# A two-layer hybrid network on one core: the first six expert chunks issued by ScalarE's DMA queue

## The diff under test

`load_chunk` becomes a function of the engine that issues. ScalarE issues chunk 0 after head 3 of the attention, chunk 1 after its last head, chunks 2, 3 and 4 behind `oT_ps`, and chunk 5 between its two square roots of the first norm, each behind the wait that SyncE had for it. SyncE keeps chunk 6 and all later ones.

```diff
+        def load_chunk(eng, l, n):
+            if n >= PLACES:
+                eng.wait_ge(chunk_used, LAYER_CHUNKS * l + n - PLACES + 1)
...
+            eng.dma_start(at.rearrange("p (e n) -> p e n", e=PER_QUAD), src.rearrange("e p n -> p e n")).then_inc(ld, 16)
         @block.sync
...
             for n in range(6 * KD, LATE):
                 load_ada(n)
 
-            sp.wait_ge(conv_ps, 2 * CT)
-            load_chunk(0, 0)
-            sp.wait_ge(conv_ps, 3 * CT)
-            load_chunk(0, 1)
-            sp.wait_ge(oT_ps, 1)
-            for n in (2, 3, 4):
-                load_chunk(0, n)
-            sp.wait_ge(y_ps, 4)
-            load_chunk(0, 5)
             sp.wait_ge(x_ready, 2)
-            load_chunk(0, 6)
+            load_chunk(sp, 0, 6)
             sp.wait_ge(third_ps, LATE_M)
             for n in range(7, LAYER_CHUNKS):
-                load_chunk(0, n)
+                load_chunk(sp, 0, n)
...
         @block.scalar
...
                     act.activation(ada_buf(n), ada_buf(n), ACT.Copy, scale=c_silu[:, n % KD:n % KD + 1]).then_inc(ada_scaled, 1)
-            norm_rstd(0)
+                if h == CT - 1:
+                    act.wait_ge(conv_ps, 2 * CT)
+                    load_chunk(act, 0, 0)
+            act.wait_ge(conv_ps, 3 * CT)
+            load_chunk(act, 0, 1)
+            act.wait_ge(oT_ps, 1)
+            for n in (2, 3, 4):
+                load_chunk(act, 0, n)
+            norm_rstd(0, 0)
+            act.wait_ge(y_ps, 4)
+            load_chunk(act, 0, 5)
+            norm_rstd(0, 1)
```

More of the change, by code:

```diff
@@ L472, in build @@
         SMALL_LOADS = 5 + 4 * SUBLAYERS
+        def load_chunk(eng, l, n):
+            if n >= PLACES:
+                eng.wait_ge(chunk_used, LAYER_CHUNKS * l + n - PLACES + 1)
+            i, r = n // CHUNKS, n % CHUNKS
+            dst, ld, _ = chunk(l, n)
+            src = (wg_d, wu_d, wd_d)[r // 2][EXPERTS * l + PER_QUAD * i:EXPERTS * l + PER_QUAD * (i + 1),
+                                             :, D * (r % 2):D * (r % 2 + 1)]
+            at = PLACE_ORDER[l][n % PLACES]
+            if at == SPLIT_PLACE:
+                eng.dma_start(M[:, 5120:8192].rearrange("p (e n) -> p e n", e=3), src[0:3].rearrange("e p n -> p e n"))\
+                  .then_inc(ld, 16)
+                eng.dma_start(dst[3], src[3]).then_inc(ld, 16)
+                return
+            at = W[:, 4096 * at:4096 * (at + 1)] if at < 6 else (M[:, 12288:16384], M[:, 8192:12288])[at - 6]
+            eng.dma_start(at.rearrange("p (e n) -> p e n", e=PER_QUAD), src.rearrange("e p n -> p e n")).then_inc(ld, 16)
         @block.sync
@@ L490, in load_ln @@
                 sp.dma_start(ln_b[:, :], lnb_d[s].partition_broadcast(P)).then_inc(ln_ld, 16)
[L492 to L507, removed]
             def load_router(l):
@@ L637, in _ @@
             sp.wait_ge(w_lo_ready, RET_PARTS)
-            load_chunk(1, 0)
+            load_chunk(sp, 1, 0)
             load_part(RAW_PARTS + 2)
@@ L642, in _ @@
             sp.wait_ge(ret_ps, 2 * RET_CHUNKS)
-            load_chunk(1, 1)
+            load_chunk(sp, 1, 1)
             load_part(RAW_PARTS + 4)
             sp.wait_ge(ada_used, BLOCKS)
-            load_chunk(1, 2)
+            load_chunk(sp, 1, 2)
             sp.wait_ge(ryT_ps, RH)
-            load_chunk(1, 3)
+            load_chunk(sp, 1, 3)
             sp.wait_ge(y_ps, 8)
@@ L652, in _ @@
                     sp.wait_ge(third_ps, THIRDS)
-                load_chunk(1, n)
+                load_chunk(sp, 1, n)
             load_ln(3)
@@ L681, in h_banks, with norm_rstd @@
                     ins.then_inc(hT_odd, 1)
[L683 to L686, removed]
+            def norm_rstd(s, t):
+                act.wait_ge(var_ready, 2 * s + t + 1)
+                act.activation(rstd[:, t:t + 1], rvar[:, t:t + 1], ACT.Sqrt).then_inc(rstd_made, 1)
             def router(l):
@@ L827, in _ @@
             experts(0)
-            norm_rstd(1)
+            for t in range(TT):
+                norm_rstd(1, t)
             h_banks(2)
@@ L884, in _ @@
                     turned_y(n)
-            norm_rstd(2)
+            for t in range(TT):
+                norm_rstd(2, t)
             h_banks(3)
@@ L890, in _ @@
             experts(1)
-            norm_rstd(3)
+            for t in range(TT):
+                norm_rstd(3, t)
         @block.tensor
```

## What the kernel has to compute

```python
for l in range(DEPTH):
    shift, scale, gate = adaln(c, ada_mix_w[l], ada_mix_b[l])     # silu(c) @ w + b, w is 1024 x 3072
    h = modulate(x, shift, scale)
    y = ab_mixer(h, ...) if l % 2 == 0 else retention_mixer(h, ...)
    x = layer_norm(ALPHA * x + (1.0 + gate) * y, ln_mix_g[l], ln_mix_b[l])
    shift, scale, gate = adaln(c, ada_ffn_w[l], ada_ffn_b[l])
    h = modulate(x, shift, scale)
    y = hier_moe(h, ...)                                          # 32 experts, top 2 in one group
    x = layer_norm(ALPHA * x + (1.0 + gate) * y, ln_ffn_g[l], ln_ffn_b[l])

def expert_step(acc, params):                                     # over all 32 experts
    wg, wu, wd, cw = params
    y = (jax.nn.silu(hf @ wg) * (hf @ wu)) @ wd                   # 1024 x 256, 1024 x 256, 256 x 1024
    return acc + cw[:, None] * y, None
```

## Baseline

| | |
|---|---|
| median of three runs | 903.29 us (900.76 to 906.18) |
| the profiled execution | 900.81 us, span 899.0 us |
| busy share of the span | PE 83%, PEld 57%, VectorE 45%, ScalarE 22%, GpSimd 13% |
| moved by DMA | 307.71 MB, 342 GB/s over the span |
| chain that ended last | PE 41%, DMA 30%, VectorE 15%, issue 5% |

### Its profile

The page is one execution under the profiler, slowest core; times in us unless marked ns, Lnnn a source line. Parts: engine busy times, 40 slices in busy tenths (PEclk is TensorE's granted clock), DMA queues, the critical chain, the costliest instruction groups (busy, mean ns, idle before and its releaser), DMA issues.

```text
span 899.0 us, 11515 instructions
## 1 busy us (share of the span) xinstructions
PE 749.9 (83%) x4840; PEld 513.4 (57%) x4840; DVE 406.9 (45%) x704; ACT 200.0 (22%) x373; POOL 114.6 (13%) x52
## 2 busy tenths in 40 slices
PE   1399889689998777886987999989879999878883
PEld 1177664366665445533666788868666666545531
DVE  4857988831110011005695977886661111011005
ACT  0025341121111011102223344644222111001100
POOL 1000231020000000031487600000020000000030
PEclk9599999879999999998998999999979999989988
DMA  9989788999999999998694798678498999999994
GB/s 330 363 326 323 246 274 304 386 409 409 409 408 410 409 409 409 409 409 312 215 329 140 278 338 291 237 276 328 143 411 312 409 409 409 408 409 409 409 409 168
DMA packets 94239, 307.71 MB, mean 342 GB/s; under 512 B 10821, under 2 KB 11878, under 8 KB 94058
## 3 DMA queue, kind: packets, MB, share of 16 engines
q1 hardware_dynamic: 91872, 306.85, 89.5%
q10 hardware_dynamic: 2314, 0.10, 0.2%
HBM read 305.89 MB, written 1.05 MB: 341 GB/s over the span
## 4 chain that ended last, share of the span: by engine, by line
PE 41%; DMA 30%; DVE 15%; issue 5%; SPq 3%; POOL 3%; ACT 2%; DVEq 0%; ACTq 0%; POOLq 0%
DMA W<-in_moe_w_up 13%; PE PS L964 8%; PE PS L999 8%; DMA W<-in_moe_w_down 5%; DMA M<-in_ada_mix_w 4%; PE PS L1036 4%; DVE M L1390 4%; PE PS L974 3%; DMA M<-in_moe_w_up 3%; PE PS L1272 2%; PE PS L1274 2%; PE PS L1273 2%; SPq L507 2%; DMA gates<-in_moe_w_up 2%; PE PS L1328 2%
## 5 line engine op out<-in xcount | busy, mean ns | idle before, releaser
L964 PEld LDWEIGHTS PS<-M,x 128*128 128x128 f32 x512 | 123.2, 335 | 9.0 <-issue 6.4
L964 PE MATMUL PS<-M,x 128*128 128x128 f32 x512 | 126.2, 408 | 2.3 <-DVE M L1563 2.3
L1588 DVE TENSOR_TENSOR M<-M,PS 128x256 f32<-128x256 f32 x16 | 9.7, 607 | 229.0 <-ACT M L708 229.0
L999 PE MATMUL PS<-W,M 128*32 128x256 f32 x1344 | 86.5, 405 | 22.9 <-DMA W<-in_moe_w_up 12.1
L999 PEld LDWEIGHTS PS<-W,M 128*32 128x32 f32 x1344 | 46.7, 116 | 64.0 <-issue 27.4
L1348 DVE TENSOR_TENSOR w_lo<-W,w_hi 128x2048 fp32r<-128x2048 f32 x25 | 66.8, 2674 | 21.9 <-ACT w_hi L822 21.8
L1272 PE MATMUL PS<-w_hi,h_hi 128*128 128x512 f32 x176 | 70.6, 401 | 6.2 <-DVE w_lo L1348 6.2
L700 ACT ACTIVATE M<-PS,mod_c 128x128 f32<-128x128 f32 x128 | 48.2, 457 | 104.1 <-PE PS L964 104.1
L1390 DVE SCALAR_TENSOR_TENSOR M<-M,c_silu 128x1024 f32<-128x1024 f32 x49 | 62.9, 1283 | 16.8 <-DMA M<-in_ada_mix_w 11.5
L1274 PE MATMUL PS<-w_hi,h_lo 128*128 128x512 f32 x176 | 69.2, 393 | 0.0
L1273 PE MATMUL PS<-w_lo,h_hi 128*128 128x512 f32 x176 | 69.1, 393 | 0.0
(11 more groups left out here) (278 smaller groups left out, 1067.7 us busy)
## 6 DMA issues: line engine op xcount, KB each, us to landing
W<-in_moe_w_down SPq DMA_DIRECT2D x24, 2048.0 KB, 23.9
W<-in_moe_w_gate SPq DMA_DIRECT2D x21, 2048.0 KB, 23.6
W<-in_moe_w_up SPq DMA_DIRECT2D x21, 2048.0 KB, 23.7
W<-in_ret_w_in SPq DMA_DIRECT2D x24, 1024.0 KB, 6.5
M<-in_ada_mix_w SPq DMA_DIRECT2D x40, 512.0 KB, 5.0
M<-in_moe_w_gate SPq DMA_DIRECT2D x8, 2048.0 KB, 21.9
M<-in_ada_ffn_w SPq DMA_DIRECT2D x24, 512.0 KB, 5.3
M<-in_moe_w_up SPq DMA_DIRECT2D x6, 2048.0 KB, 23.8
```

Source lines behind the costliest of these rows:

```text
L964: ins = pe.matmul(o, xk[:, t, k, :], sel[b][:, t].rearrange("p e s -> p (e s)"), start=(t == 0), stop=(t == TT - 1))
L999: ins = pe.matmul(PS[SLOTS * e:SLOTS * (e + 1), GU, FE * u:FE * (u + 1)], xselT[:, k, SLOTS * e:SLOTS * (e + 1)], w[e][:, FE * kk:FE * (kk ...
```

## On the chip

Run time went up by 0.96%.

The changed kernel takes 913.91 us (median of four runs, 911.46 to 918.13) against 904.20 us for the kernel before in the same runs: 9.7 us more, a ratio of 1.0096 with a 95% interval of 1.0065 to 1.0128. The work and the bytes are the same; 12.6 MB of them now go by ScalarE's queue, q10.

A forecast was written before the change was run, and what follows sets the result against it. The prediction took the DMA engines' saturated chunk stream as the bound: the residual's 14 us delay frees the first room at 211 us, chunk 9 starts 7 to 8 us late, and 903.3 + 7 = 910 us, between 900 and 917.

The forecast's parts named there:

- What bounds the stage: Expert chunk stream: DMA engines set the pace, turning to chunk 9 at about 204 us; its delay carries to layer's end.
- The most that an early start could give: Chunk 9, issued at 197.25 us, reached by the engines at about 204: at most about 7 us to gain.
- Half of the bandwidth for the ring: Before the residual, modulation loads sharing with chunks 1 to 4 get about half of 409 GB/s.
- The delay of the residual: First residual starts at 172 us instead of 157.5; 14 modulation loads, 7.3 MB, and four chunks, 8.4 MB, take 36 us.
- The sum: First room freed 14 us later, at 211 us; chunk 9 starts 7 to 8 us after 204; 903.3 + 7 = 910 us.
- The other side: Modulation loads keep most bandwidth, residual moves under 2 us, chunks fill idle engine time: 5 us earlier, 898 us; faster 0.16.

The follow-up runs named there:

- the light kernel before: The kernel before the change, with modulation loads 48 to 59 cut to 128 of their 1024 columns; 901.73 us, ratio 0.9950 to the uncut kernel before.

## Review

### Why the prediction was right, and which of its terms were off

The main cause of the 9.7 us: the chunks that ScalarE issues early share the DMA engines with the modulation loads, whose sums the first residual waits for in VectorE's program. The residual starts 17.8 us later (157.50 to 175.28 us), everything behind it follows, and PE frees the first room for chunk 9 17.7 us later. Before, chunk 9 had stood in line behind earlier chunks, so 9.4 us of this cost nothing: it lands 8.3 us later, and so does the rest of the stream. It is shown from several sides. With all six chunks on ScalarE's queue but issued at the old time, the kernel took 905.97 us beside 904.73. With only chunks 1 to 4 early it took 908.43, and with only chunk 0 early 904.06. With the modulation loads 48 to 59 cut to an eighth, the changed kernel took 900.35 us and the kernel before 901.73: the residual still starts 10.0 us later, but chunk 9 is issued 9.1 us later, no more than it had stood in line, and no loss is left.

- **What bounds the stage.** The prediction said that nine chunks keep the engines busy until about 204 us, and that the start of chunk 9 sets the end of the layer. The layer's last expert matmuls start at 411.22 us before and 419.84 after, 8.6 us later, with chunk 9 landing 8.3 us later. With only chunks 1 to 4 early they end 2.4 us later and chunk 9 lands 2.1 us later. So the start of chunk 9 does set the end of the layer. That the nine chunks would still be through by about 205 us with the change did not hold: chunks 7 and 8 came late too, and they were through at 213.2. It changed nothing in the sum, since chunk 9 was issued after that, at 214.91 us. The chain of waits of the kernel before and of the kernel after, at these matmuls:

```profile
411.22 1.92 PE PS L1036 x16
```

```profile
419.84 1.92 PE PS L1041 x16
```

- **The most that an early start could give.** The prediction said 7 us, from the issue of chunk 9 at 197.25 to 204 us. The line was longer: chunk 9 took 18.3 us to land where idle engines take 8.9, so 9.4 us. The estimate left out the modulation loads that were still on the way at 158 us and the time that an idle engine needs from issue to landing; how much belongs to each was not measured. With only four chunks early, the issue moved by 11.3 us and the landing by 2.1.
- **Half of the bandwidth for the ring.** The prediction gave the modulation loads half of 409 GB/s. From 142 to 174 us the modulation loads' queue moved 5.94 MB and that of the chunks 6.72, and a modulation load landed in 9.4 us instead of 4.9. It held.
- **The delay of the residual.** The prediction gave it 14.5 us, all from chunks 1 to 4; measured, with all six moved, 17.8. The two do not match term by term. Chunks 1 to 4 moved alone delay it by 11.0 us: the sum counted 14 modulation loads still needed at 136 us, but VectorE sums only twelve after that time, 48 to 59. Chunk 0, which the sum put at nothing, delays it by 2.9 us when moved alone: the modulation loads of the attention share the engines with it too. About 1 us of the 17.8 was there before the first chunk was issued. The remaining 3 us or so appear only with all the chunks moved, and no run takes them apart. The prediction also let chunks 1 to 4 go at 136 us; they went at 139.8, because the attention was late.
- **The sum.** 14 less 7 gave 7 us; measured in the trace it is 17.7 less 9.4, 8.3 us. Both sizes were too small, and their errors mostly cancel, so the nearness of the forecast of 910 us to the 913.91 measured is in part luck. The four chunks that the sum reckoned with cost 3.7 us by themselves, about half of its 7.
- **The other side**, that the modulation loads would keep most of the bandwidth and the kernel gain 5 us, did not happen: the queues shared evenly.

What stays open: about 1 us of the 8.3 at chunk 9's landing is a delay that was in the trace before the change could act (an activation on ScalarE ahead of the first chunk's issue starts at 107.70 us, 106.70 before), so the change itself moved it by some 7 us in this pair of executions, while the medians are 9.7 us apart. The profiled execution of the changed kernel is 8.6 us behind at the end of the first expert layer and 12.2 us at its end; the one of the kernel before, 900.81 us, is among the fastest of its runs. In the trace what is added behind the first layer arises before the second layer's experts start (668.23 us before, 680.48 after), in stages that the change does not touch; no run was made on it.

### What to carry to other kernels

Before moving bulk loads forward into a stage where the DMA engines seem to have room, ask whether a load there is already waited for: here the engines were already busy for 81 to 89% of the time between 110 and 156 us, with a modulation load on the chain, and bulk loads on a second queue took that load's time from 4.9 to 9.4 us. Then work out from the far end what an early start can give at all: only nine places can be filled before PE frees the first, so filling them sooner could save at most the 9.4 us for which chunk 9 stood in line, and would then end in idle engines. A good test is to keep the new queue and put the issue back to its old time, and to compare when the first load behind the full buffers lands.

### What the runs showed of the hardware

A modulation load of 64 KB beside a queue of 2 MB chunks took 6.3 us to land, against 1.7 us without them and 9.4 us for a load of 512 KB: an eighth of the bytes saved only a third of the time. The cut makes the packets smaller and not fewer: 1203 packets carried 0.55 MB of the cut loads' queue from 143 to 160 us, where 1627 had carried 5.94 MB with whole loads. That fits queues which take turns by packets, but no run changed the number of packets alone. The 1.7 us is from the DMA view of 143 to 155 us of the light kernel before:

```profile
M<-in_ada_mix_w SPq DMA_DIRECT2D x5, 64.0 KB, 1.7
```

Moving the issue to a second engine gave no bandwidth: the two queues together moved 410 GB/s from 156 to 175 us, as one did before (409). The Trainium skill, "DMA: Bandwidth & Descriptors", section "Issuing engines are not separate DMA queues", says that loads issued by different engines run on the same 16 DMA engines, and the trace agrees.

ScalarE was held 10.84 us by the issue of its fourth chunk after 139 us, while the three before it took 2.4 us together. A table load that stood behind it on ScalarE began only at 153.15 us. It cost nothing here, since the activation after that was released by VectorE only at 180.13 us.
